# A bidirectional RWKV-7 recurrence: values turned once per chunk ahead of the first chunk, outputs' products behind the state's, first solve on VectorE

**Profiler page.** How to read it: one execution, slowest core, us unless ns; L and a number is a source line. 1 busy time by engine, 2 the same in 40 slices (tenths; PEclk the granted TensorE clock), 3 DMA queues, 4 the chain that set the end, 5 groups by cost and what they waited for, 6 DMA issues and landing times. The chain is left out here.

```text
span 3391.0 us, 64118 instructions
## 1 busy us (share of the span) xinstructions
PE 3053.2 (90%) x26764; PEld 2452.2 (72%) x26764; DVE 1544.3 (46%) x1959; ACT 1070.4 (32%) x2041; POOL 797.0 (24%) x937
## 2 busy tenths in 40 slices
PE   7879989997928899997899599999999999799999
PEld 4554548885527899996566478888888888588887
DVE  4555533333854555542543544444444444333433
ACT  4435541113623444433333321111111111222222
POOL 4434530001656666641222600000000000000000
PEclk9989999998958999998999799999999999899999
DMA  3331122331763333323463411111111111621220
GB/s 112 130 87 36 35 58 58 72 74 39 291 225 108 99 110 106 97 84 101 156 197 119 143 50 49 49 42 39 49 49 49 49 49 37 244 98 50 96 99 35
DMA packets 209174, 311.47 MB, mean 92 GB/s; under 512 B 63193, under 2 KB 134233, under 8 KB 205874
## 3 DMA queue, kind: packets, MB, share of 16 engines
q1 hardware_dynamic: 207506, 307.02, 28.0%
q10 hardware_dynamic: 1440, 1.18, 0.1%
HBM read 208.16 MB, written 99.99 MB: 91 GB/s over the span
## 5 line engine op out<-in xcount | busy, mean ns | idle before, releaser
L91 PE MATMUL up_p<-h_hi,up_w_hi 128*128 128x512 f32 x1408 | 549.0, 390 | 41.8 <-DVE h_lo L1995 38.8
L92 PE MATMUL up_p<-h_lo,up_w_hi 128*128 128x512 f32 x1408 | 548.4, 389 | 0.0
L93 PE MATMUL up_p<-h_hi,up_w_lo 128*128 128x512 f32 x1408 | 548.3, 389 | 0.0
L1947 ACT COPY up_raw<-up_p 128x512 f32<-128x512 f32 x176 | 103.1, 588 | 748.1 <-PE up_p L93 748.1
L91 PEld LDWEIGHTS up_p<-h_hi,up_w_hi 128*128 128x128 f32 x1408 | 264.7, 188 | 99.8 <-issue 44.9
L93 PEld LDWEIGHTS up_p<-h_hi,up_w_lo 128*128 128x128 f32 x1408 | 264.8, 188 | 55.1
L92 PEld LDWEIGHTS up_p<-h_lo,up_w_hi 128*128 128x128 f32 x1408 | 264.8, 188 | 54.6
L91 PE MATMUL down_p<-down_act_hi,down_w_hi 128*128 128x512 f32 x704 | 274.7, 390 | 23.2 <-DVE down_act_lo L2152 23.2
L2005 DVE TENSOR_SCALAR up_con<-up_raw,vecs_sb 128x2048 f32<-128x2048 f32 x44 | 59.3, 1348 | 514.1 <-ACT up_raw L1947 514.1
L92 PE MATMUL down_p<-down_act_lo,down_w_hi 128*128 128x512 f32 x704 | 274.4, 390 | 0.0
L93 PE MATMUL down_p<-down_act_hi,down_w_lo 128*128 128x512 f32 x704 | 274.3, 390 | 0.0
(11 more groups left out here) (232 smaller groups left out, 6292.3 us busy)
## 6 DMA issues: line engine op xcount, KB each, us to landing
rec_inp<-gate_chunks SPq DMA_DIRECT2D x64, 512.0 KB, 3.5
up_w<-in_w_up SPq DMA_DIRECT2D x44, 512.0 KB, 4.0
act_out<-up_con SPq DMA_DIRECT2D x22, 1024.0 KB, 4.3
down_act<-act_out SPq DMA_DIRECT2D x88, 256.0 KB, 2.7
gate_chunks<-gates_out SPq DMA_DIRECT2D x4, 4096.0 KB, 12.1
first_w<-in_w_attn SPq DMA_DIRECT2D x24, 512.0 KB, 3.9
rkv_chunks<-rwkv_project_mix SPq DMA_DIRECT2D x12, 1024.0 KB, 6.4
gate_chunks<-gates_out SPq DMA_DIRECT2D x4, 3072.0 KB, 11.8
```

The source lines that it names most:

```text
L91: pe.matmul(out, w_hi, x_hi, start=start, stop=False)
L92: pe.matmul(out, w_hi, x_lo, start=False, stop=False)
L93: return pe.matmul(out, w_lo, x_hi, start=False, stop=stop)
L1947: nc.scalar.copy(raw[:, half, 1 + n * NT:1 + (n + 1) * NT], p_u[:, half, n]).then_inc(S["copied_" + c], 1)
```

**Starting point.**

| what | value |
|---|---|
| median of 3 runs | 3397.75 us (3385.12 to 3398.22) |
| the profiled execution | 3392.86 us, its span 3391.0 us |
| TensorE busy (share of the span) | 3053.2 us (90%) |
| VectorE busy | 1544.3 us (46%) |
| ScalarE busy | 1070.4 us (32%) |
| GpSimd busy | 797.0 us (24%) |

**Computes.**

```python
def rwkv7_step(S, inp):
    r, w, k, v, a, b = inp
    sa = jnp.einsum('dbhvk,dbhk->dbhv', S, a)
    S = S * w[..., None, :] + sa[..., None] * b[..., None, :] + v[..., :, None] * k[..., None, :]
    y = jnp.einsum('dbhvk,dbhk->dbhv', S, r)
    return S, y
...
    xs = (dirs(shared(heads(r))), dirs(heads(decay)), dirs(heads(kd)),
          dirs(shared(heads(v))), dirs(shared(-kk)), dirs(b))
    S0 = jnp.zeros((N_DIRS, B, H, N, N), jnp.float32)
    _, y = lax.scan(rwkv7_step, S0, xs)
```

**Change tried.**

- Each chunk of values is turned once, in the slots from -8 to -3, three chunks of each direction per slot; ScalarE copies it from PSUM and stores it to a scratch tensor. The slots of the chunks load it from there, two ahead. The raw values are loaded into the tiles that later hold the turned keys.
- TensorE's order in a slot is now x, masked ak, u, masked rb, h, y, keys' turning, cross, gram, corner. The order of ScalarE's copies is as before, without the copy of the values.
- The solve of the first four chunks, which lies in the slots from -4 to -1, is done by VectorE, the others by GpSimd as before; the function that issues it moves out of the GpSimd block and takes the engine as an argument.
- Masks are loaded without two that the recurrence doesn't use, and the semaphores and buffers follow.

```diff
@@ -991,6 +991,8 @@
     PARTS = (0.31, 0.62, 0.93, 1.0)
     SLOTS = range(-LAG - 1, NCH)
     live = lambda c: 0 <= c < NCH
+    TURNS = 3
+    turns = lambda c: range(max(0, (c + LAG) * TURNS), min(NCH // 2, (c + LAG + 1) * TURNS))
     with ExitStack() as ctx:
         def sb(n, *s):
             return [ctx.enter_context(nc.sbuf_tensor(f"rec_{n}{d}", [P, *s], F32)) for d in range(2)]
@@ -1020,7 +1022,8 @@
         akrk = sb("akrk", 2, RU, 2 * L)
         rb = sb("rb", 2, RU, L)
         toks = sb("toks", RU, 2, L)
-        vtok = sb("vtok", RU, L)
+        raw_v = lambda d, r: toks[d][:, :, r % 2]
+        vtok = sb("vtok", 2, RU, L)
         xs = sb("xs", RU, L)
         us = sb("us", RU, L)
         H = sb("H", 2, RU, L)
@@ -1062,6 +1065,34 @@
         def done_all(eng, name, n):
             if n > 0:
                 eng.wait_ge(G[name], n)
+
+        costs = [2 * (BL - 1 - b) * (b + 1) + 60 for b in range(BL - 1)]
+        share = np.cumsum(costs) / sum(costs)
+
+        def solve(eng, ops, g, i):
+
+            if i == 0:
+                done_all(eng, "returned", g)
+                ops.memset(V[:, :, :], 0.0).then_inc(G["eye_zero"], 1)
+                done_all(eng, "eye_zero", g + 1)
+                ops.memset(V.rearrange("p a c -> p (a c)")[:, 0:BL * BL:BL + 1], 1.0).then_inc(
+                    G["eye_set"], 1)
+                done_all(eng, "eye_set", g + 1)
+                done_all(eng, "turned", g + 1)
+            before = PARTS[i - 1] if i else 0.0
+            for b in range(BL - 1):
+                if not before < share[b] <= PARTS[i] + 1e-9:
+                    continue
+                below, cols, n = slice(b + 1, BL), slice(0, b + 1), BL - 1 - b
+                steps = 2 * (g * (BL - 1) + b)
+                product = part[:, 0:n * (b + 1)].rearrange("p (a c) -> p a c", c=b + 1)
+                done_all(eng, "step", steps)
+                ops.tensor_tensor(product, W[:, below, b].unsqueeze(2).to_broadcast([P, n, b + 1]),
+                   V[:, b, cols].unsqueeze(1).to_broadcast([P, n, b + 1]), ALU.mult).then_inc(
+                    G["step"], 1)
+                done_all(eng, "step", steps + 1)
+                op = ops.tensor_tensor(V[:, below, cols], V[:, below, cols], product, ALU.add)
+                op.then_inc(G["step"], 1)
 
         with nc.Block() as block:
             @block.sync
@@ -1081,12 +1112,18 @@
                         sp.dma_start(inp[d][:, f % 2, 4 * RU:].rearrange("p m t -> p (m t)"),
                                      rkv_dram[:, at, 0:RU * L]).then_inc(S[parity("in", f)][d], 16)
 
+                def load_raw(r):
+                    for d in DIRS:
+                        done(sp, "v", d, r - 1)
+                        sp.dma_start(raw_v(d, r), rkv_dram[:, at_chunk(r, d), 2 * RU * L:3 * RU * L].rearrange(
+                            "p (m t) -> p m t", t=L)).then_inc(
+                            S[parity("raw", r)][d], 16)
+
                 def load_v(c):
                     for d in DIRS:
-                        done(sp, "v", d, c - 1)
-                        sp.dma_start(vin[d][:, c % 2].rearrange("p m t -> p (m t)"),
-                                     rkv_dram[:, at_chunk(c, d), 2 * RU * L:3 * RU * L]).then_inc(
-                            S[parity("v", c)][d], 16)
+                        done(sp, "y", d, c - 1)
+                        sp.dma_start(vtok[d][:, c % 2].rearrange("p m t -> p (m t)"),
+                                     K.v_chunks[at_chunk(c, d)]).then_inc(S[parity("v", c)][d], 16)
 
                 def store(c):
                     for d in DIRS:
@@ -1110,15 +1147,24 @@
                             G["first_quarter_in"], 16)
 
                 load(0)
-                sp.dma_start(masks[:, :], K.d["masks"]).then_inc(G["mask_in"], 16)
+                sp.dma_start(masks[:, :], K.d["masks"][:, 0:mask_at["running0"][0]]).then_inc(G["mask_in"], 16)
                 load(1)
-                load_v(0)
+                for r in range(2):
+                    load_raw(r)
                 for c in SLOTS:
-                    if live(c + 2):
-                        if c + 2 >= 1:
-                            load_v(c + 2)
                     if c + LAG + 2 >= 2 and live(c + LAG + 2):
                         load(c + LAG + 2)
+                    for r in turns(c):
+                        if r + 2 < NCH // 2:
+                            load_raw(r + 2)
+                    if c == -1:
+                        for d in DIRS:
+                            for n in ("kept_even", "kept_odd"):
+                                sp.wait_ge(S[n][d], 16 * (NCH // 4))
+                        load_v(0)
+                        load_v(1)
+                    if c >= 0 and live(c + 2):
+                        load_v(c + 2)
                     if live(c):
                         store(c)
                     if c == NCH - 8:
@@ -1151,14 +1197,14 @@
 
                 def x_part(c, d):
                     done(pe, "ak_masked", d, c + 1)
-                    done(pe, "v_copied", d, c + 1)
+                    done(pe, parity("v", c), d, 16 * (c // 2 + 1))
                     done(pe, "h_added", d, c)
                     done(pe, "h_decayed", d, c)
                     to = bank[d][0][:, :, 0:L]
                     for u in range(RU):
                         if c > 0:
                             pair(to[:, u], ar[d][:, c % RING, u, 0:L], H[d][:, c % 2, u], True, False)
-                        mm = pair(to[:, u], akrk[d][:, c % 2, u, 0:L], vtok[d][:, u], c == 0, True)
+                        mm = pair(to[:, u], akrk[d][:, c % 2, u, 0:L], vtok[d][:, c % 2, u], c == 0, True)
                     mm.then_inc(S["x"][d], 1)
 
                 def u_part(c, d):
@@ -1199,15 +1245,16 @@
                         S["rb"][d], 1)
 
                 def tok_part(c, d):
-                    done(pe, "v_copied", d, c)
+                    done(pe, "v_copied", d, NCH // 2)
+                    done(pe, "tok_copied", d, c)
                     B = bank[d][3].rearrange("p u (j t) -> p u j t", j=2)
                     turned(B[:, :, 0], bt[d][:, c % RING])
                     turned(B[:, :, 1], kt[d][:, c % RING]).then_inc(S["tok"][d], 1)
 
-                def v_part(c, d):
-                    done(pe, "tok_copied", d, c + 1)
-                    done(pe, parity("v", c), d, 16 * (c // 2 + 1))
-                    turned(bank[d][3][:, :, 0:L], vin[d][:, c % 2]).then_inc(S["v"][d], 1)
+                def v_part(r, d):
+                    done(pe, "v_copied", d, r - 1)
+                    done(pe, parity("raw", r), d, 16 * (r // 2 + 1))
+                    turned(bank[d][3 - r % 2 * 3][:, :, 0:L], raw_v(d, r)).then_inc(S["v"][d], 1)
 
                 def gram(f, d):
 
@@ -1243,12 +1290,15 @@
                     now, ahead, front = live(c), live(c + 1), live(c + LAG)
                     for go, stage, n in ((now, x_part, c), (ahead, ak_part, c + 1), (now, u_part, c),
                                          (ahead, rb_part, c + 1), (now and c < NCH - 1, h_part, c),
-                                         (ahead, tok_part, c + 1), (now, y_part, c), (ahead, v_part, c + 1),
+                                         (now, y_part, c), (ahead, tok_part, c + 1),
                                          (ahead, cross, c + 1), (front, gram, c + LAG),
                                          (ahead, corner, c + 1)):
                         if go:
                             for d in DIRS:
                                 stage(n, d)
+                    for r in turns(c):
+                        for d in DIRS:
+                            v_part(r, d)
 
             @block.scalar
             def _(act):
@@ -1300,10 +1350,14 @@
                     done(act, parity("y", c), d, 16 * (c // 2))
                     copy(ys[d][:, c % 2], bank[d][1][:, :, 0:L]).then_inc(S["y_copied"][d], 1)
 
-                def v_copy(c, d):
-                    done(act, "v", d, c + 1)
-                    done(act, "y", d, c)
-                    copy(vtok[d][:, :, :], bank[d][3][:, :, 0:L]).then_inc(S["v_copied"][d], 1)
+                def v_copy(r, d):
+                    done(act, "v", d, r + 1)
+                    done(act, parity("kept", r), d, 16 * (r // 2))
+                    copy(vtok[d][:, r % 2], bank[d][3 - r % 2 * 3][:, :, 0:L]).then_inc(S["v_copied"][d], 1)
+                    done(act, "v_copied", d, r + 1)
+                    act.dma_start(K.v_chunks[at_chunk(r, d)],
+                                  vtok[d][:, r % 2].rearrange("p m t -> p (m t)")).then_inc(
+                        S[parity("kept", r)][d], 16)
 
                 def cross_copy(m, d):
                     done(act, "cross", d, m + 1)
@@ -1319,56 +1373,31 @@
                     now, ahead, front, after = live(c), live(c + 1), live(c + LAG), live(c + LAG + 1)
                     for go, stage, n in ((now, x_copy, c), (now, u_copy, c), (after, decay, c + LAG + 1),
```

(24 more changed lines are left out.)

**Estimate beforehand.** It took TensorE to bound the recurrence, busy 508.33 of 549 us, with ScalarE's chain newly exposed. Terms 81 - 6 - 10 + 15 - 6 = +74 us gave 3472 us, range 3435 to 3525.

**After the run.** New time over old: 1.0354, so slower.

The changed kernel takes 3514.97 us (median of 4 runs, 3509.62 to 3517.32) where the kernel before, measured beside it, takes 3397.98 us: a ratio of 1.0354, 95% interval 1.0337 to 1.0372, or 117 us more. The profiled execution took 3515.53 us.

The account below looks back on a forecast made before the run.

Parts of the forecast that it names:

- The size of the wait: Cross product, 31 chunk slots: TensorE idles some 3.5 us for ScalarE's chain, less 0.9 us of turning; +81 us in all.
- 10 us of old waits: Chunk slots: TensorE's existing waits for the outputs' copy, 10.5 us, fall in with the new wait; -10 us.
- a little for the last slots: Last eight chunk slots: they have no growth on ScalarE, 0.73 us each; -6 us.
- The clock: Chunk slots: the clock can fall behind a TensorE pause; if a third of the slots pay 1.5 us, +15 us.
- The slots ahead of the first chunk: Ahead of the first chunk: first solve moved to VectorE, against each chunk's added load, copy and store; net -6 us.

**Why the prediction held in its direction and its range, and where its terms were off.**

It forecast 3472 us, 3435 to 3525, with slower by over 0.5% at 0.89. The kernel took 3515 us. Of its terms, two were mis-sized.

**The main cause.** The change moved TensorE's outputs' product ahead of the turning of the keys and left ScalarE's order as it was. The cross product shares a bank with the outputs and waits for their copy, and that copy stands on ScalarE behind the copy of the turned keys, the growth and the spread, 3.2 us of work. The bank is not all of it: the spread is an input of the cross product, and in the changed kernel's slot at 1421 us ScalarE ended it for the first direction at 1423.27 us, only 1.15 us ahead of the outputs' first copy. By these rows a bank of its own for the outputs would have taken at most a third of the wait away, an estimate that no run tried. In the kernel before, TensorE computed the outputs and turned the values in that time; after, it waits: 104.0 us in 31 slots, 3.4 us each. Two kernels with one edit each show it. The changed kernel with ScalarE's outputs' copy, growth and spread moved ahead of the keys' copy took 3383.5 us, ratio 0.998 to the kernel before, the wait down to 14.3 us. The kernel before with TensorE's new order alone took 3477.3 us, ratio 1.025, with 62.0 us of the same wait.

**The size of the wait: right.** The prediction reckoned 3.5 us of idle a slot, less the 0.93 us of the values' turning that went out, 10 us of old waits and a little for the last slots. The wait measured 3.4 us a slot, and the turning's 29 us did go: with ScalarE's order mended, the slots took 532.8 us (first x product to the first product of the next stage) where they took 557.1 us before, with about 4 us more of the outputs' wait (14.3 against 10.5 us) in them.

**The clock: mis-sized.** The prediction said that a third of the slots might pay 1.5 us, +15 us in all. In one slot of the changed kernel an idle of 3.5 us was followed by TensorE at the lower of its two levels (granted clock 0.50, that is 1.2 GHz), and most of the cross, gram and corner products ran at about half pace. Filling the idle of each slot with 112 products that nobody reads made the kernel 42 us faster (3472.8 us; 39 us by the ratios to the kernel before). For the same products TensorE was busy 537.8 us in the changed kernel and 480.6 us with ScalarE's order mended, 57 us less. So the clock cost some 40 to 57 us, about three times the term. What failed in that term is the share of the slots: from the first cross product to the end of the corner products, the 24 slots that also have gram products took 3.6 to 5.3 us, and 2.9 to 3.2 us with the idle filled; the seven behind them took 2.7 to 3.6 us, and 2.1 to 2.2 us. All 31 slots were longer, by 0.6 to 2.4 us each and 48 us together. The Trainium skill, page "TensorE: Matmul & The Clock Gate", section "HAM oscillation — how this bites in real kernels", describes a kernel in which each pass waits and pays the return of the clock each time. This trace agrees, with a mean clock of 0.87 over the slots against 0.97 before.

**The slots ahead of the first chunk: wrong in sign.** The prediction put them at -6 us, as a gain of the solve on VectorE net of the turning. From ScalarE's table load to the first x product they took 14.8 us more (81.9 to 96.7 us). The stretch parts at the memset with which the solve begins:

| | table load to solve | solve to first x product |
|---|---|---|
| before | 24.4 us | 57.6 us |
| first solve alone on VectorE | 26.3 us | 51.3 us |
| changed, solve back on GpSimd | 43.7 us | 57.0 us |
| changed | 45.6 us | 51.1 us |

The solve on VectorE does gain 6 us in its part, and 4 us net of the 2 us that it begins later. The turning costs some 19 us ahead of it. The step that failed is the one that set the turning's load, copy and store below the gain of the solve: each load has to land before TensorE can go on, and the next slot's gram products stand behind the turning in TensorE's order. Raw values have tiles for two chunks of each direction only, so that the load of a slot's third chunk starts when the first has been turned, and TensorE waits for it. The waits of the changed kernel from 957 to 1022 us and the third turnings of three slots show it:

```profile
PE rec_bank L1195 <- DMA rec_toks<-rkv_chunks: 24.1, 7, 5.8
```

```profile
969.84 1.97 PE L1195 MATMUL rec_bank<-consts_sb,rec_toks 64*64 64x64 f32 x32 [3.31 <-DMA rec_toks<-rkv_chunks]
...
982.25 1.99 PE L1195 MATMUL rec_bank<-consts_sb,rec_toks 64*64 64x64 f32 x32 [5.84 <-DMA rec_toks<-rkv_chunks]
...
993.51 1.98 PE L1195 MATMUL rec_bank<-consts_sb,rec_toks 64*64 64x64 f32 x32 [5.35 <-DMA rec_toks<-rkv_chunks]
```

These slots took 11.3 to 12.4 us each, from gram product to gram product, where the same slots took 4.2 to 5.7 us before. Whether the loads are slow (5.8 us from issue to landing, median of all 32) because the DMA engines are 85% busy in that stretch or because they are written in short strided pieces was not tried.

**The sum.** Of the profiled executions: 104.0 - 10.5 us for the wait, +29.8 us for TensorE's busy time (the values' turning out, the clock in), 13.2 us less of other idle time, which makes the 110.1 us of the slots; +14.8 us ahead of them. The forecast 74 us against the measured 117 us lacks the greater part of the clock and has the slots ahead of the first chunk with the wrong sign. The other idle time fell where the forecast had nothing: TensorE's pauses that the profile puts down to no other engine went from 23.0 to 9.4 us, for a cause that stays open. Without these 13.2 us the kernel would have taken about 3528 us, above the range, so that the hit of the range is in part luck.

**What to carry to other kernels.**

Where engines run fixed orders, an edit to one order has to be read against the others: ask behind what the copy stands that the next product waits for. One stage moved on TensorE cost the kernel before 87 us here, and one stage moved on ScalarE gave the changed kernel back all of its 117 us. A wait that recurs in each pass of a TensorE-bound loop is to be priced with the clock behind it, here 1.3 us or more for 3.4 us of waiting, and work moved "into idle time" with the loads that it waits for.

**What the runs showed of the hardware that was not expected.**

Work that nobody needs can make a kernel faster: 3472 products in the waits, about 100 us of TensorE time by the pace of 112 in 3.3 us, gained some 40 us, as the products behind them ran at the upper clock (mean clock of the slots 0.99 with them, 0.87 without).

An operation of VectorE with two inputs in SBUF took 0.4 us longer when it began while GpSimd worked on two inputs of its own. In the solve of the changed kernel (VectorE, the last line without GpSimd beside it; then GpSimd in the microseconds of the first two):

```profile
1009.41 0.79 DVE L1090 TENSOR_TENSOR rec_part<-rec_W,rec_V 128x220 f32<-128x220 f32 x1
1010.24 0.80 DVE L1094 TENSOR_TENSOR rec_V<-rec_V,rec_part 128x220 f32<-128x220 f32 x1
...
1029.99 0.39 DVE L1094 TENSOR_TENSOR rec_V<-rec_V,rec_part 128x220 f32<-128x220 f32 x1
```

```profile
1009.20 0.76 POOL L1391 TENSOR_TENSOR rec_b<-rec_inp,rec_grow 128x256 f32<-128x256 f32 x1 [8.09 <-ACT rec_grow L1327]
1009.92 0.86 POOL L1392 TENSOR_TENSOR rec_k<-rec_inp,rec_grow 128x256 f32<-128x256 f32 x1
```

For 220 columns 0.39 us became 0.79 us, and GpSimd's 0.72 us for 256 columns, as in a slot without such an overlap, became 0.86 us. The addition hardly depends on the length: with the first solve on VectorE in the kernel before, 87 columns took 0.65 us beside GpSimd, where they took 0.25 us in the changed kernel with GpSimd idle. Nine of the 62 operations of the changed kernel's solve met it, some 3.7 us of its time; what the stretch would be without it, no run shows. The Trainium skill, page "GPSIMD Engine Reference", section "8. Key points", says that the two engines share their interfaces to SBUF and contend when VectorE's instruction has two inputs there; these rows agree.
